# The weighing of x for the state in odd chunks: behind the first pair of history copies on GpSimd instead of in front of it

## The chip, the cores and the metric

One Trainium2 chip, all 8 cores. Each core runs the same program: it works through one prompt of 2048 tokens and through 16 of the 128 sampled tokens. The metric is the device time of the slowest core, in microseconds, and less is better. The engines of a core are named TensorE (PE in the profile, its weight loads PEld), VectorE (DVE), ScalarE (ACT), GpSimd (POOL) and SyncE (SP, which issues DMAs).

## The reference

One layer of a hybrid decoder. What matters here is the state of the scan: per chunk of 128 tokens, x is weighed with `decay_to_end * dt`, multiplied with B into `chunk_states`, and added to the state, which was first multiplied by the chunk's decay. The causal convolution (width 4) needs the last three columns of each channel group from the tile before, its history.

```python
xbc, conv_new = causal_dwconv(xbc, conv_buf, conv_w, conv_b)      # width 4, x/B/C
dt = softplus(dt_raw + dt_bias); a = -exp(a_log)
acum = cumsum(dtc * a)                                            # per chunk of 128
y_diag = einsum('bclsgr,bcsgrp->bclgrp', cb * decay * dtc, xc)
decay_to_end = exp(acum[:, :, -1:] - acum)
chunk_states = einsum('bclgn,bclgr,bclgrp->bcgrpn', bc, decay_to_end * dtc, xc)
h = exp(acum[:, :, -1]) * h + chunk_states                        # chunk by chunk
y_off = einsum('bclgn,bcgrpn,bclgr->bclgrp', cc, h_in, exp(acum))
y = rmsnorm((y_diag + y_off + d_skip * xs) * silu(z)); m = pool_mixer(v)
x = x + concat(y, m) @ w_out
x = x + (silu(gate) * val) @ w_down                               # ConvFFN, width 3
```

For the sampled tokens the state is read from memory, updated with one token and stored: `h = dec * h + dt * x * B`, `y = sum(h * C)`.

## The kernel before

The program has three stages: the sampled tokens' projections, then the mixer over the prompt (projections, convolution, scan, pooling, output projection), then the ConvFFN. The change lies in the mixer, which takes its tokens in 16 chunks of 128 (`NCH`), two to a tile of 256. The loop over slots `c` runs from -4 to 16. In slot c the engines work on several things at once: the scan of chunk c, the projections of the next tile (in channel groups of 128, ten per slot, eight of them with a convolution), the output projection of chunk c-2, and a part of the sampled tokens' state.

There is no scheduler. Each engine has its own program, in the order in which its block is written, and semaphores tie them together. So an instruction that waits holds up all that is written behind it on the same engine.

What the engines do in slot c around the change:

- **GpSimd** (the block that calls `state_terms`, `decay_state`, `weigh_x`, `history_save`, `history_load`, `window_sum`, `window_shift`): first the two products of a sampled state step (`state_terms(e, c, 0)`: L1675 with C, L1677 with B), then `decay_state` (L1642, the state H32 times the chunk's decay), and a loop over i from 0 to 9. For each i below 8 it saves the history of group i (`history_save`, L1621, after ScalarE has written the raw group, L1097) and loads the history of group i + 4 (`history_load`, L1616, after VectorE has ended the convolution of group i, since the buffers `Rst` are four). `weigh_x` (L1630) writes `xw`, x of the chunk times its weights. Sums for the pooling windows (L1659) stand at i = 0 to 3, the second sampled state step's products at i = 1, the third's at i = 4.
- **VectorE**: the product of x with D (`y_off`, L1344, three per chunk), the scaled off-diagonal part (L1349), `mix` (L1365, six per chunk, the decay matrix times C·B), `gated` (L1392), the residual of chunk c-2 (L1434, two halves), `conv` on pairs of groups (L1383, six instructions for two groups), `state_step` (L1522 sums GpSimd's product over the state, L1524 updates), `window_mean` (L1507), `state_add` (L1426), and `y_evict` (L1417). Its second `state_step` stands behind `conv` of groups 0 and 1 and in front of the second residual; `window_mean` and `conv` of groups 2 and 3 follow.
- **TensorE**: `ydiag_mm` k (L817) needs `mix` k; `state_mm` 0 and 1 (L831) need `xw`, and the second half also the second residual of chunk c-2, because they share a bank. Behind them stand the gate's projection (`gate_mm`, L751) and groups 4 and on (`group_mm`, L738).
- **ScalarE**: `decay_exp` (L1078), the copies of the projected groups (`group_tap`, L1097 and L1100), SiLU of groups (L1126) and gate (L1199), and norms.

Sampled state steps exist in slots -3 to 12, three per slot. Projections of a next tile exist up to slot 13.

Of the kernel before, what the change touches and what calls it, by code (L numbers as in the profile page):

```python
# [61 lines left out]
def build_pass(table):  # L62
# [212 lines left out]
    def load_up(e, b):  # L275
        lo, hi = UPB[b]
        e.dma_start(out=up_view[b], in_=w_up_v[:, :, lo * 128:hi * 128]).then_inc(*w_up_in[b].did())
# [61 lines left out]
    with nc.Block() as block:  # L339
# [119 lines left out]
        def _(e):  # L459
# [6 lines left out]
            for i, (dst, pieces) in enumerate(vec_pieces):  # L466
                e.wait_ge(*vec_tr.after(i))
                e.tensor_copy(dst, ps[:, 7, 0:sum(n for _, n in pieces)]).then_inc(*const_dve.did("vec", i))
# [58 lines left out]
        def _(e):  # L527
            e.wait_ge(*const_made.after("ident"))
            for i, (dst, pieces) in enumerate(vec_pieces):
                rows = sum(n for _, n in pieces)  # L530
                e.wait_ge(*vec_in[i].total())
                if i:
                    e.wait_ge(*const_dve.after("vec", i - 1))
                e.transpose(ps[:, 7, 0:rows], stage_v[0:rows, :], ident[0:rows, 0:rows]).then_inc(*vec_tr.did(i))
# [134 lines left out]
    def heads(v, n):  # L669
        return bc(v.unsqueeze(2), [128, n, P])  # L670

    def is_chunk(c):
        return 0 <= c < NCH
# [5 lines left out]
    def next_tile(c):  # L679

        t = c // 2 + 1
        return t if 0 <= t < NT1 else None
# [27 lines left out]
    def wait(e, sig, *event):  # L710

        if event in sig.table:
            e.wait_ge(*sig.after(*event))
# [11 lines left out]
    with nc.Block() as block:  # L725
# [883 lines left out]
        def history_load(e, n):  # L1609
            if not 0 <= n < 16 * NT1:  # L1610
                return
            wait(e, conv_dve, n - 4, 2)
            wait(e, conv_pool, n - 4, "save")
            wait(e, conv_pool, n - 16, "save")
            wait(e, init_pool, "halo")
            e.tensor_copy(Rst[n % 4][:, 0:3], halo[:, CONV_ORDER[n % 16], :]).then_inc(*conv_pool.did(n, "load"))  # L1616

        def history_save(e, n):
            wait(e, conv_act, n, "raw")
            e.wait_ge(*conv_pool.after(n, "load"))  # L1620
            e.tensor_copy(halo[:, CONV_ORDER[n % 16], :], Rst[n % 4][:, T1:T1 + 3]).then_inc(*conv_pool.did(n, "save"))  # L1621

        def weigh_x(e, c):
            if not is_chunk(c):
                return
            t, j = c // 2, c % 2
            wait(e, ssd_dve, t, "w2")
            wait(e, chan_act, t, "tok", 2)
            wait(e, ssd_mm, c - 1, "state", 1)
            e.tensor_tensor(xw[:].rearrange("p (h d) -> p h d", h=H), x_tok[t % 2][:, j, :].rearrange("p (h d) -> p h d", h=H),  # L1630
                            heads(w2[t % 2][:, j * H:(j + 1) * H], H), ALU.mult).then_inc(*ssd_pool.did(c, "xw"))

        def decay_state(e, c):
            if not is_chunk(c):
                return
            t, j = c // 2, c % 2
            wait(e, ssd_act, t, "cdecH")
            wait(e, ssd_dve, c - 1, "state", 1)
            wait(e, ssd_act, c - 1, "H16")
            wait(e, init_pool, "H32")  # L1640
            Hv = H32[:].rearrange("p (h d) -> p h d", d=P)
            e.tensor_tensor(Hv, Hv, heads(cdecH[t % 2][:, j, :], 12), ALU.mult).then_inc(*ssd_pool.did(c, "decay"))  # L1642

        def window_sum(e, c, n):

            g, step, lo, src, dst = SUMS[n]
            if not is_chunk(c) or c % 2 != g // 2:
                return
            t = c // 2
            wait(e, proj_free, "g", 2 * t - 2 + g // 2, 8 + g % 2)  # L1650
            if g >= 2:
                wait(e, win_dve, t, 1, "m")
            else:
                wait(e, win_dve, *((t - 1, 2, "m") if g == 0 else (t - 1,)))
            if step > 1:
                e.wait_ge(*win_pool.after(t, "sum", n - 1))
            else:
                wait(e, win_pool, t, "shift", g)
            e.tensor_tensor(dst[:, lo:L], src[:, lo:L], src[:, lo - step:L - step], ALU.add).then_inc(*win_pool.did(t, "sum", n))  # L1659

        def window_shift(e, c, g):

            t = next_tile(c)
            if t is None or t == 0 or c % 2 != g // 2:
                return
            wait(e, win_dve, *((t - 1, g, "m") if g < 3 else (t - 1,)))
            wait(e, win_pool, t - 1, "sum", LASTSUM[g])
            e.tensor_copy(V[:, g, 0:15], V[:, g, T1:T1 + 15]).then_inc(*win_pool.did(t, "shift", g))

        def state_terms(e, c, k):  # L1670
            for i in steps(c)[k:k + 1]:
                s, rows = step_rows(i)
                e.wait_ge(*h_ld[i % 2].after(i))
                wait(e, h_dve, i - 1, "y")
                e.tensor_tensor(Pb, Hs[i % 2], bc(C_r[:].unsqueeze(1), [128, PC, NST]), ALU.mult).then_inc(*h_pool.did(i, "hc"))  # L1675
                wait(e, h_dve, i - 1, "h")
                e.tensor_tensor(Tb, bc(dtx_r[:, s, rows].unsqueeze(2), [128, PC, NST]), bc(B_r[:].unsqueeze(1), [128, PC, NST]),  # L1677
                                ALU.mult).then_inc(*h_pool.did(i, "xb"))

        @block.gpsimd  # L1680
        def _(e):
            e.memset(halo[:], 0.0).then_inc(*init_pool.did("halo"))
            e.memset(V[:], 0.0).then_inc(*init_pool.did("V"))
            for i in range(2):
                e.memset(Cz[i][:], 0.0).then_inc(*init_pool.did(*(("Cz",) if i else ("Cz", 0))))
            for i in range(2):
                e.memset(Bz[i][:], 0.0).then_inc(*init_pool.did(*(("Bz",) if i else ("Bz", 0))))
            e.memset(H32[:], 0.0).then_inc(*init_pool.did("H32"))
            e.memset(H16[:], 0.0).then_inc(*init_pool.did("H16"))
            for n in range(4):  # L1690
                history_load(e, n)
            for c in SLOTS:
                t = next_tile(c)
                state_terms(e, c, 0)
                if not is_chunk(c) and t is None:
                    state_terms(e, c, 1)
                    state_terms(e, c, 2)
                    continue
                j = c % 2
                n0 = 16 * t + 8 * j if t is not None else 0  # L1700
                ng = 8 if t is not None else 0
                decay_state(e, c)
                if j:
                    weigh_x(e, c)
                for i in range(10):
                    if i < ng:
                        history_save(e, n0 + i)
                        history_load(e, n0 + i + 4)
                    if i == 0 and j == 0:
                        weigh_x(e, c)  # L1710
                    if i == 0 and c == NCH - 2:
                        load_up(e, 2)
                    elif i == 0 and c == NCH - 1:
                        wait(e, proj_mm, "z", NCH - 2, 2)
                        load_up(e, 5)
                    if i == 1:
                        state_terms(e, c, 1)
                    elif i == 4:
                        state_terms(e, c, 2)
                    for n in ((0, 3, 4), (1, 2, 5), (6, 7), (8, 9), (), (), (), (), (), ())[i]:  # L1720
                        window_sum(e, c, n)
                    if i == 5:
                        window_shift(e, c, 0)
                        window_shift(e, c, 2)
                    elif i == 7:
                        window_shift(e, c, 1)
                        window_shift(e, c, 3)
                if c == NCH - 3:
                    wait(e, proj_mm, "g", NCH - 3, 9)
                    wait(e, dt_mm, NT1 - 1, "dt")  # L1730
                    load_up(e, 0)
                    load_up(e, 1)
                elif c == NCH - 2:
                    load_up(e, 3)
                    load_up(e, 4)
                elif c == NCH - 1:
                    load_up(e, 6)
                    load_up(e, 7)

            wait(e, out_mm, NCH - 1, 1)  # L1740
            for b in range(UP_EARLY, len(UPB)):
                load_up(e, b)
# [546 lines left out]
```

## Time and profile before

| what | us |
|---|---|
| median of the two runs shown | 1447.59 (1410.55 and 1484.64) |
| the profiled execution, own time | 1392.85 |
| its span (slowest core, first to last instruction) | 1391.3 |
| spans of the 8 cores | 1384.6 to 1391.3 |
| granted TensorE clock, mean, of the cores | 0.941 to 0.950 of full speed |
| PE busy | 1110.8 (80%) |
| DVE busy | 903.6 (65%) |
| ACT busy | 848.0 (61%) |
| POOL busy | 445.0 (32%) |
| L1630, the weighing of x, 16 times | 46.1, mean 2878 ns |

The span is that of one execution on core 6. A row of a timeline gives the start of an instruction (or of several like ones merged, with their number behind an x), its length in us, the engine and the line, and in brackets how long the engine stood idle before it and whose work ended the wait. The engines run side by side, so an engine's busy time costs the kernel something only where another waits for it. In the pages of this profile, buffer numbers are left out of names (Rst for Rst0 to Rst3).

### The profile page before, as it was taken

The page shows a single profiled execution, that of the slowest core. Times are in us where ns is not written, and L with a number is a line of the kernel's source. Part 1 is how long each engine was busy: PE and PEld are TensorE (multiplying, and loading weights), DVE is VectorE, ACT ScalarE, POOL GpSimd, SP SyncE. Part 2 cuts the span into 40 slices and gives each one's busy share as a digit, 9 for nine tenths or more (in the row PEclk, how much of TensorE's full clock was granted, in tenths as well). Part 3 has the DMA queues.
Part 4 walks back from the last instruction along what each step waited for, and adds up shares of the span by engine and source line. Part 5 has one row for each costly group of instructions (what it writes and reads, how often), then busy time and mean ns, then how long its engine had stood idle before and what let it go on. Part 6 is the DMA issues. An engine that isn't in the chain of part 4 may idle for free. (4 is left out here: it accounts for less than half of the span.)

```text
span 1391.3 us, 29708 instructions; the slowest of 8 cores (1384.6 to 1391.3 us)
## 1 busy us (share of the span) xinstructions
PE 1110.8 (80%) x7767; PEld 640.6 (46%) x7767; DVE 903.6 (65%) x1735; ACT 848.0 (61%) x1866; POOL 445.0 (32%) x935
## 2 busy tenths in 40 slices
PE   0243777878888888888888684799999999999997
PEld 0222455555555555555555341344444444445543
DVE  0123578787686878778778631597499379638862
ACT  1024677667667676667768431588398478737751
POOL 6003233343243334334324401473055045203310
PEclk9975899999998999999999987799999999999999
DMA  8982111121111121101115955960310130030002
GB/s 143 158 141 84 46 39 39 47 70 62 37 64 58 59 70 62 66 35 69 47 55 100 192 117 86 178 100 16 115 53 1 61 122 1 17 119 11 32 21 97
DMA packets 55880, 100.62 MB, mean 72 GB/s; under 512 B 8257, under 2 KB 35833, under 8 KB 55604
## 3 DMA queue, kind: packets, MB, share of 16 engines
q0 software_dynamic: 20832, 30.07, 14.7%
q1 hardware_dynamic: 34788, 67.58, 14.7%
q8 instruction: 67, 1.10, 0.3%
q10 hardware_dynamic: 96, 1.08, 0.3%
q14 instruction: 97, 0.79, 0.2%
HBM read 104.09 MB, written 25.76 MB: 93 GB/s over the span
## 5 line engine op out<-in xcount | busy, mean ns | idle before, releaser
L2177 PE MATMUL ps<-hnA,WA 128*128 128x512 bf16 x1408 | 313.1, 383 | 30.6 <-PEq L725 26.5
L1938 DVE SCALAR_TENSOR_TENSOR A<-R,vecB,A 128x512 f32<-128x512 f32 x352 | 243.4, 747 | 62.0 <-ACT A L2081 55.0
L2177 PEld LDWEIGHTS ps<-hnA,WA 128*128 128x128 bf16 x1408 | 137.0, 99 | 195.9 <-issue 38.5
L738 PE MATMUL ps<-hnA,WA 128*128 128x256 bf16 x1280 | 174.8, 283 | 34.1 <-ACT zy L1199 20.1
L1383 DVE SCALAR_TENSOR_TENSOR Acc<-Rst,vecA,Acc 128x256 f32<-128x256 f32 x384 | 164.4, 493 | 29.4 <-ACT Acc L1100 20.4
L2064 POOL COPY halo<-R 128x2 f32<-128x2 f32 x176 | 81.7, 464 | 289.1 <-ACT R L2080 284.2
L1993 PE MATMUL ps<-w_dn_sb,actT 128*128 128x512 bf16 x704 | 155.4, 379 | 1.6 <-DVE actT L1929 1.6
L738 PEld LDWEIGHTS ps<-hnA,WA 128*128 128x128 bf16 x1280 | 124.7, 101 | 68.3 <-issue 44.9
L1616 POOL COPY Rst<-halo 128x3 f32<-128x3 f32 x128 | 31.1, 245 | 341.8 <-DVE Acc L1383 326.3
L2080 ACT ACTIVATE R<-ps 128x512 f32<-128x512 f32 x176 | 105.1, 597 | 54.9 <-PE ps L2177 41.8
L2081 ACT ACTIVATE A<-ps,vecB 128x512 f32<-128x512 f32 x176 | 136.0, 773 | 0.0
L1078 ACT ACTIVATE EM<-ps,nacum 128x128 bf16<-128x128 f32 x384 | 107.9, 387 | 0.4 <-PE ps L773 0.2
L1993 PEld LDWEIGHTS ps<-w_dn_sb,actT 128*128 128x128 bf16 x704 | 68.6, 98 | 83.5 <-issue 4.4
L870 PE MATMUL ps<-WA,ycatS 128*128 128x512 bf16 x384 | 103.7, 394 | 0.2
L751 PE MATMUL ps<-WA,hnA 128*128 128x512 bf16 x384 | 100.6, 409 | 0.2 <-ACT Acc L1100 0.2
L1955 DVE TENSOR_TENSOR WA<-ps,WA 128x512 f32<-128x512 f32 (+1 forms) x34 | 23.1, 690 | 104.9 <-DMA WA<-x2s 57.2
L771 PE MATMUL ps<-tri,dtA 128*128 128x128 bf16 x384 | 69.7, 221 | 26.1 <-ACT EM L1078 23.9
L2061 POOL COPY R<-halo 128x2 f32<-128x2 f32 x176 | 78.9, 448 | 0.8 <-POOL halo L2064 0.2
L1097 ACT ACTIVATE Rst<-ps 128x256 f32<-128x256 f32 x128 | 49.1, 383 | 42.0 <-PE ps L738 34.8
L1199 ACT ACTIVATE zy<-ps 128x512 f32<-128x512 f32 x48 | 28.3, 590 | 73.3 <-PE ps L751 73.3
L1126 ACT ACTIVATE xc<-Acc,vecA 128x256 bf16<-128x256 f32 x96 | 44.9, 502 | 43.3 <-DVE Acc L1383 43.2
L772 PE MATMUL ps<-tri,dtA 128*128 128x128 bf16 x384 | 69.8, 221 | 0.0
(260 smaller groups left out, 2019.8 us busy)
## 6 DMA issues: line engine op xcount, KB each, us to landing
WA<-w_up POOLq DMA_DIRECT2D x10, 1024.0 KB, 17.9
xin<-x_p SPq DMA_DIRECT2D x16, 512.0 KB, 4.1
xres<-x_p SPq DMA_DIRECT2D x16, 512.0 KB, 4.6
x2s<-xres SPq DMA_DIRECT2D x16, 512.0 KB, 2.7
WA<-x2s SPq DMA_DIRECT2D x16, 512.0 KB, 4.0
y_p<-WA SPq DMA_DIRECT2D x16, 512.0 KB, 2.7
Hs<-st_ssm SPq DMA_DIRECT2D x48, 128.0 KB, 2.1
ssm_s<-Hs SPq DMA_DIRECT2D x48, 128.0 KB, 1.7
```

The costliest lines, as they stand in the source:

```text
L738: m = e.matmul(ps[:, bank, 0:T1], w_x_sb[:, kc, col:col + 128], hnT[t % 2][:, kc, :], start=kc == 0, stop=kc == 7)
L751: m = e.matmul(ps[:, bank, :], hnT[t % 2][:, kc, j * 128:(j + 1) * 128], w_z_sb[:, kc, b * 512:(b + 1) * 512], start=kc == 0, stop=kc == 7)
L870: m = e.matmul(ps[:, 6 + hh, :], lhs, w_out_sb[:, kc, hh * 512:(hh + 1) * 512], start=kc == 0, stop=kc == 15)
L1078: m = e.activation(EM[(6 * c + k) % 4][:, h % 4, :], ps[:, 2 + k % 2, (h % 4) * 128:(h % 4 + 1) * 128], AF.Exp, bias=nacum[t % 2][:, hj:hj ...
L1383: e.scalar_tensor_tensor(Acc[n % 6], Rst[n % 4][:, k:k + T1], cw(k, CONV_ORDER[n % 16]), Acc[n % 6], ALU.mult, ALU.add).then_inc(*conv_dve ...
L1938: e.scalar_tensor_tensor(At(half, fc), Rt(half, fc)[:, k:k + T2], fw(k, cc), At(half, fc), ALU.mult, ALU.add).then_inc(*up_dve.did(t, fc, ...
L1993: m = e.matmul(ps[0:n, b, :], actT[:, fc, j * 128:j * 128 + n] if j < SJ else actS[:, fc, :], w_dn_sb[:, fc, hh * 512:(hh + 1) * 512], sta ...
L2061: e.tensor_copy(Rt(half, fc)[:, 0:2], halo2[:, cc, :]).then_inc(*up_pool.did(t, fc, half, "load"))
L2064: e.tensor_copy(halo2[:, cc, :], Rt(half, fc)[:, T2:T2 + 2]).then_inc(*up_pool.did(t, fc, half, "save"))
L2080: e.activation(Rt(half, fc)[:, 2:2 + T2], accp, AF.Copy).then_inc(*up_act.did(t, fc, half, "raw"))
L2081: e.activation(At(half, fc), accp, AF.Identity, scale=fw(2, cc), bias=fb(cc)).then_inc(*up_act.did(t, fc, half, "tap"))
L2177: m = e.matmul(ps[:, 2 * half + fc % 2, :].rearrange("p (a b) -> p a b", a=2), w_up_of(kc, cc), hnA[:, :, kc, :], start=kc == 0, stop=kc == 7)
```

## The change

In every slot, `weigh_x` now stands in the loop at i = 0, behind `history_save` of group 0 and `history_load` of group 4. Before, this was so in even slots only, and in odd slots it stood between `decay_state` and the loop.

```diff
@@ -1700,13 +1700,11 @@
                 n0 = 16 * t + 8 * j if t is not None else 0
                 ng = 8 if t is not None else 0
                 decay_state(e, c)
-                if j:
-                    weigh_x(e, c)
                 for i in range(10):
                     if i < ng:
                         history_save(e, n0 + i)
                         history_load(e, n0 + i + 4)
-                    if i == 0 and j == 0:
+                    if i == 0:
                         weigh_x(e, c)
                     if i == 0 and c == NCH - 2:
                         load_up(e, 2)
```

On GpSimd, in the six odd slots 1 to 11, the difference is this piece (L1677 is the end of the first sampled state step, L1642 the decay of the state, L1621 the save of group 0's history, L1616 the load of group 4's):

```order
 L1677 TENSOR_TENSOR Hs<-dtx_r,B_r 128x256
 L1642 TENSOR_TENSOR H<-H,cdecH 128x768
-L1630 TENSOR_TENSOR xw<-x_tok,w 128x1536
-L1621 COPY halo<-Rst 128x3
-L1616 COPY Rst<-halo 128x3
+L1621 COPY halo<-Rst 128x3
+L1616 COPY Rst<-halo 128x3
+L1630 TENSOR_TENSOR xw<-x_tok,w 128x1536
 L1659 TENSOR_TENSOR SA<-V 128x270
 L1659 TENSOR_TENSOR SB<-SA 128x268
```

The weighing has moved past one save and one load; the two window sums and everything behind them keep their order. What follows it in the changed kernel, again in an odd slot with sampled state steps, from the load of group 4 to the second step's products (L1675 and L1677) and the window sum that the second `window_mean` of the slot reads:

```order
L1616 COPY Rst<-halo 128x3
L1630 TENSOR_TENSOR xw<-x_tok,w 128x1536
L1659 TENSOR_TENSOR SA<-V 128x270
L1659 TENSOR_TENSOR SB<-SA 128x268
L1621 COPY halo<-Rst 128x3
L1616 COPY Rst<-halo 128x3
L1675 TENSOR_TENSOR Hs<-Hs,C_r 128x256
L1677 TENSOR_TENSOR Hs<-dtx_r,B_r 128x256
L1659 TENSOR_TENSOR SA<-SB 128x264
```

The weighing is now the first of these after the load; the sampled products stand five instructions behind it. In slot 13, which has no sampled state step (L1668 shifts the pooling's input and ends slot 12), the piece is:

```order
 L1668 COPY V<-V 128x15
 L1642 TENSOR_TENSOR H<-H,cdecH 128x768
-L1630 TENSOR_TENSOR xw<-x_tok,w 128x1536
-L1621 COPY halo<-Rst 128x3
-L1616 COPY Rst<-halo 128x3
+L1621 COPY halo<-Rst 128x3
+L1616 COPY Rst<-halo 128x3
+L1630 TENSOR_TENSOR xw<-x_tok,w 128x1536
 L1659 TENSOR_TENSOR SA<-V 128x270
 L1659 TENSOR_TENSOR SB<-SA 128x268
```

In slot 15 there are no projections of a next tile and so no history copies, and the order stays as it was. No instruction is added or taken out, and nothing moves on the other engines.

## Rows read from the trace of the kernel before

**Rows 1.** The page: busy time of each engine, its share of the span, its instructions.

```profile
PE 1110.8 (80%) x7767; PEld 640.6 (46%) x7767; DVE 903.6 (65%) x1735; ACT 848.0 (61%) x1866; POOL 445.0 (32%) x935
```

**Rows 2.** Two stretches: us, busy us (instructions) of each engine, clock, DMA, GB/s.

```profile
110.00:830.00 720.00, 570.82 (x4781) 382.12 (x4782) 521.86 (x1152) 484.40 (x1238) 250.38 (x499) 0.93 0.25 67
...
830.00:1391.00 561.00, 513.62 (x2721) 242.83 (x2718) 366.09 (x540) 345.50 (x598) 167.36 (x379) 0.96 0.26 65
```

**Rows 3.** Waits from 270 to 830 us: who <- whom, total us, times, longest.

```profile
DVE y_r L1522 <- POOL Hs L1675: 54.6, 22, 5.2
...
PE ps L831 <- DVE xres L1434: 24.0, 11, 3.2
...
PE ps L817 <- DVE EM L1365: 18.2, 18, 2.5
```

**Rows 4.** Timeline, start of chunk 7: start us, us, engine, line, operation [idle before <- releaser].

```profile
470.85 2.94 POOL L1630 TENSOR_TENSOR xw<-x_tok,w 128x1536 bf16<-128x1536 bf16 x1
...
471.09 3.25 DVE L1344 TENSOR_TENSOR xD<-x_tok,D 128x512 bf16<-128x512 bf16 x1
...
474.11 0.28 POOL L1621 COPY halo<-Rst 128x3 f32<-128x3 f32 x1 [0.32 <-ACT Rst L1097]
...
474.86 0.48 DVE L1365 TENSOR_TENSOR EM<-EM,CBsb 128x256 bf16<-128x256 bf16 x2
...
475.49 0.28 PE L817 MATMUL ps<-x_tok,EM 128*128 128x64 bf16 x4 [1.49 <-DVE EM L1365]
```

**Rows 5.** Timeline, the product with D at the start of chunk 6.

```profile
428.12 0.69 DVE L1344 TENSOR_TENSOR xD<-x_tok,D 128x512 bf16<-128x512 bf16 x1
```

**Rows 6.** Timeline, middle of chunk 7.

```profile
485.71 0.18 POOL L1616 COPY Rst<-halo 128x3 f32<-128x3 f32 x1 [11.32 <-DVE Acc L1383]
...
487.91 0.72 POOL L1675 TENSOR_TENSOR Hs<-Hs,C_r 128x256 f32<-128x256 f32 x1
...
488.74 0.42 DVE L1522 TENSOR_REDUCE y_r<-Hs 128x4 f32<-128x256 f32 x1 [2.95 <-POOL Hs L1675]
...
491.24 0.49 PE L831 MATMUL ps<-xw,Bz 128*128 128x384 bf16 x2 [1.23 <-DVE xres L1434]
...
497.61 3.31 DVE L1383 SCALAR_TENSOR_TENSOR Acc<-Rst,vecA,Acc 128x256 f32<-128x256 f32 x6
```

**Rows 7.** Timeline, middle of chunk 6.

```profile
443.67 2.76 POOL L1630 TENSOR_TENSOR xw<-x_tok,w 128x1536 bf16<-128x1536 bf16 x1
...
448.42 0.42 DVE L1522 TENSOR_REDUCE y_r<-Hs 128x4 f32<-128x256 f32 x1 [4.90 <-POOL Hs L1675]
...
450.93 0.80 PE L831 MATMUL ps<-xw,Bz 128*128 128x384 bf16 x2 [2.92 <-DVE xres L1434]
...
451.52 2.97 PE L751 MATMUL ps<-WA,hnA 128*128 128x512 bf16 x8
```

**Rows 8.** The stretch from 451 to 454 us of chunk 6, columns as in group 2.

```profile
451.00:454.00 3.00, 3.00 (x9) 1.14 (x10) 3.00 (x8) 0.26 (x1) 0.00 (x0) 0.55 0.56 218
```

**Rows 9.** Timeline, VectorE's sums of the sampled state in chunks 6 and 8, a product in 8.

```profile
461.35 0.42 DVE L1522 TENSOR_REDUCE y_r<-Hs 128x4 f32<-128x256 f32 x1 [0.92 <-POOL Hs L1675]
...
531.04 0.42 DVE L1522 TENSOR_REDUCE y_r<-Hs 128x4 f32<-128x256 f32 x1 [4.90 <-POOL Hs L1675]
...
533.56 0.49 PE L831 MATMUL ps<-xw,Bz 128*128 128x384 bf16 x2 [2.91 <-DVE xres L1434]
...
542.62 0.42 DVE L1522 TENSOR_REDUCE y_r<-Hs 128x4 f32<-128x256 f32 x1 [0.92 <-POOL Hs L1675]
```

**Rows 10.** Timeline, chunk 13, which has no sampled state step.

```profile
721.95 0.28 PE L817 MATMUL ps<-x_tok,EM 128*128 128x64 bf16 x4 [1.03 <-DVE EM L1365]
...
734.44 0.62 POOL L1659 TENSOR_TENSOR SA<-SB 128x264 f32<-128x264 f32 x1
...
737.31 2.07 DVE L1383 SCALAR_TENSOR_TENSOR Acc<-Rst,vecA,Acc 128x256 f32<-128x256 f32 x5 [1.24 <-ACT Acc L1100]
```

**Rows 11.** Timeline, TensorE at the start of chunk 1.

```profile
225.42 0.28 PE L817 MATMUL ps<-x_tok,EM 128*128 128x64 bf16 x4 [0.72 <-DVE EM L1365]
```

## The prediction

> **What bounds the kernel now.** I read the page's busy times first. TensorE is busy 80% of the span and GpSimd 32% [rows 1], so by the shares alone a move on GpSimd should not matter. The table of stretches says where this is too simple. In the mixer, from 110 to 830 us, TensorE is busy 571 of 720 us and VectorE 522, while in the ConvFFN behind it TensorE is busy 514 of 561 us [rows 2]. The mixer is a ring of engines that wait for one another, 16 chunks of some 41 us each (531.04 - 448.42 = 82.6 us for two [rows 7, 9]), and the change touches only it. The list of waits then names who waits for whom. Two waits matter: VectorE for GpSimd's products of the sampled state, 54.6 us in 22 times, and TensorE for VectorE's residual, 24.0 us in 11 times. The second is the first passed on, since the residual (L1434) stands right behind the sampled state step (L1522) on VectorE. A third, TensorE for VectorE's `mix`, 18.2 us in 18 times, belongs to the place that the weighing leaves [rows 3]. Last I read the timelines of an odd and an even chunk side by side, because the even chunks already have the order that the odd ones get.
>
> **What the old place costs.** In chunk 7 the weighing runs on GpSimd from 470.85 for 2.94 us. VectorE's product with D starts at 471.09 and takes 3.25 us, until GpSimd has ended [rows 4]. The same instruction takes 0.69 us where GpSimd reads nothing beside it [rows 5]. So VectorE loses 3.25 - 0.69 = 2.56 us. It is not all on the path: what follows is the second `mix` at 474.86, for which TensorE's second diagonal product waits 1.49 us [rows 4]. That wait is what the removal can return to TensorE. I find it as 1.49 us in chunks 3, 5, 7 and 9, a little more in 11, less in 13 (1.03) and in 1 (0.72) [rows 4, 10, 11]. TensorE's next group then comes earlier, and so do ScalarE's exponentials, VectorE's last two `mix` and the convolution of groups 0 and 1. I take the 1.49 us and not 2.56, since the path to this convolution goes through TensorE and ScalarE, and VectorE's lost time counts only where they wait for it. The save of group 0's history is no gain: it starts at 474.11 after a wait for ScalarE's copy, with the weighing already over [rows 4].
>
> **What the new place costs.** GpSimd's load of group 4's history waits for the end of the convolution of groups 0 and 1: it starts at 485.71 after 11.32 us of idle time. From there GpSimd runs two window sums, a save and a load, and reaches the sampled product at 487.91. VectorE stands idle 2.95 us for it, and TensorE 1.23 us for the residual behind it [rows 6]. This is the same within 0.1 us in chunks 3, 5, 7, 9 and 11. The weighing now goes between the load and the window sums. In chunk 6, where it is there already, it takes 2.76 us, VectorE waits 4.90 us and TensorE 2.92 us [rows 7]; an even chunk has one window sum less at this point. So in odd chunks VectorE's wait becomes 2.95 + 2.76 = 5.71 us, and TensorE's 1.23 + 2.76 = 3.99 us. Nothing hides it: VectorE has the step in hand, behind it are the residual, the gate product, the evictions and the convolution of groups 2 and 3, and TensorE's whole second half of the slot (gate, groups 4 to 9) is behind the state product. `xw` itself is in time: ready at about 485.9 + 2.8 = 488.7, while the first state product stands at 491.24 - 1.23 - 0.49 = 489.5.
>
> **The clock.** A longer stop of TensorE has a second price. Behind the 2.92 us wait of chunk 6 the state product took 0.80 us, and the gate's eight matmuls 2.97 us [rows 7], and the granted clock from 451 to 454 us was 0.55, that is, mostly the lower of the two levels, 1.2 GHz [rows 8]. In chunk 8 the same wait left the product at 0.49 us [rows 9]. From one sampled sum to the next took 461.35 - 448.42 = 12.93 us in chunk 6 and 542.62 - 531.04 = 11.58 us in chunk 8 [rows 7, 9]: 1.35 us for a clock that falls. The product took 0.80 in chunks 2, 4, 6, 10 and 12, so a wait of 2.9 us or more nearly always brought it. With 3.99 us odd chunks should show it too, where 1.23 us does not. Its cost there lies between nothing and 1.35 us; I take 0.4, nearer to nothing, because in an odd chunk this part is led by VectorE (its convolution of groups 4 and 5 took 3.31 us beside window sums [rows 6]) and ScalarE's copies come early for it.
>
> **The sum.** Chunks 3, 5, 7, 9 and 11: 2.76 + 0.4 - 1.49 = 1.67 us each, 8.4 us. Chunk 1 has no residual to wait for, but VectorE waits alike: 2.76 - 0.72 = 2.0 us. Chunk 13 has no sampled step. There the delay meets the window sum that the second `window_mean` reads (it runs at 734.44), and the convolution behind that waits 1.24 us for ScalarE anyway [rows 10]: 2.76 - 1.24 - 1.03 = 0.5 us. Together 8.4 + 2.0 + 0.5 = 10.9 us, so 1392.85 + 10.9 = about 1404 us. This stands against the profiled execution's own 1392.85 us (span 1391.3). The two timed runs, 1410.55 and 1484.64, give a median of 1447.59, which lies 4% higher; I do not forecast from it. 2%, about what a measurement of this kernel can tell from no change, would be 28 us.
>
> **Rival A: the old place gives back all of it, and the time stays or falls a little.** If the stall of VectorE at the start counts in full, 2.56 us per chunk return, and with the clock's cost at nothing the sum is 7 x (2.76 - 2.56) = 1.4 us, 1394 us. If besides the convolution of groups 4 and 5 no longer meets the window sums (3.31 us for six instructions [rows 6], where five alone take 2.07 [rows 10], so six 2.48: 0.83 us), it is 7 x (0.20 - 0.83) = -4.4 us, 1388 us, faster than before. It decides by one point: whether the convolution of groups 0 and 1 starts more than 2.76 us earlier within the slot. For it speaks the size of the stall, against it TensorE's wait of only 1.49 us, and that the window sums keep their distance to this convolution. The Trainium skill, page "SBUF — State Buffer", section "Who interferes with whom", says that a VectorE instruction with two inputs in SBUF and a GpSimd instruction that reads SBUF exclude each other for the whole instruction, whoever came first; by that rule the stalled time is returned whole, since at the new place VectorE is waiting or reads PSUM, and the time would be this rival's 1394 us.
>
> **Rival B: the clock's fall costs in full and little comes back.** 2.76 + 1.35 - 0.72 = 3.39 us in six chunks, and 0.5 in the last: 20.8 us, 1414 us. With nothing back it is 7 x (2.76 + 1.35) = 28.8 us, 1422 us, slower by 2%. For it speaks the fall in five of six even chunks; against it, that in odd chunks ScalarE and TensorE have time in hand there.
>
> **Rival C: the move is hidden.** If the time lies with ScalarE or the DMA, 1393 us. Against it, VectorE's and TensorE's waits at this point are passed on in every chunk [rows 3].
>
> **How the numbers follow.** My forecast, slower by 4 to 18 us (1397 to 1411), gets 0.60. Rival A with C, from 1386 to 1396, gets 0.20, B 0.16, and 0.04 is left for what I don't see. The predicted time is 1404 us. The range is 1389 to 1422, from A to the end of B. Faster by over 2% would need 28 us back from stalls that hold 7 x 2.56 = 17.9 us in all: 0.02. Slower by over 2% is the far end of B and more: 0.10. The rest, 0.88, is within 2%.
>
> **What the profile afterwards would show.** The product with D at 0.7 us in odd chunks; TensorE's wait for `mix` there gone; VectorE's wait for the sampled product near 5.7 us and TensorE's for the residual near 4.0 us in chunks 3 to 11; state products of 0.8 us behind it, and a granted clock that dips there; chunks 3 to 11 each longer by 1 to 3 us, the ConvFFN unchanged. I am wrong if the wait of VectorE stays near 3 us, if the convolution of groups 0 and 1 comes 2.5 us earlier, or if slots keep their length although the waits have grown.

## The result, and the profile after

| | before | after |
|---|---|---|
| median of the timed runs, us | 1396.8 (42 runs) | 1409.36 (43 runs) |
| ratio, 95% interval | | 1.0074 (1.0056 to 1.0093) |
| profiled execution, own time | 1392.85 | 1406.46 |
| its span | 1391.3 | 1404.9 |
| spans of the 8 cores | 1384.6 to 1391.3 | 1389.5 to 1404.9 |
| mean granted clock, of the cores | 0.941 to 0.950 | 0.935 to 0.945 |

The changed kernel is slower by 0.74%, 10.3 us of 1396.8. Nearly half of the changed kernel's runs, and the one of 1484.64 us shown ahead, took longer with a lower granted clock on some cores; the ratio leaves such runs out and the medians in the table do not, so these lie 12.6 us apart.

The two stretches of the changed kernel, columns as in group 2 (the slot loop moved by about 10 us, and so did the borders):

```profile
110.00:840.00 730.00, 576.54 (x4779) 382.31 (x4780) 504.15 (x1152) 483.80 (x1237) 247.07 (x494) 0.92 0.24 65
840.00:1404.00 564.00, 514.42 (x2723) 243.13 (x2720) 365.79 (x540) 345.46 (x598) 167.56 (x379) 0.96 0.26 65
```

Against [rows 2] VectorE is busy 18 us less in the mixer, though it does the same instructions, and the mixer is nevertheless longer. Where the time went, the waits of the changed kernel from 270 to 840 us show, which answer to [rows 3]:

```profile
DVE y_r L1522 <- POOL Hs L1675: 68.5, 22, 6.0
...
PE ps L831 <- DVE xres L1434: 37.0, 11, 4.0
...
PE ps L817 <- DVE EM L1365: 10.4, 14, 2.5
```

VectorE waits 13.9 us more for GpSimd, TensorE 13.0 us more for VectorE's residual, and 7.8 us less for its `mix`.

The start of chunk 7 in the changed kernel, as in [rows 4]:

```profile
474.38 0.68 DVE L1344 TENSOR_TENSOR xD<-x_tok,D 128x512 bf16<-128x512 bf16 x1
...
475.59 0.48 DVE L1365 TENSOR_TENSOR EM<-EM,CBsb 128x256 bf16<-128x256 bf16 x2
...
477.13 0.28 PE L817 MATMUL ps<-x_tok,EM 128*128 128x64 bf16 x4
```

The product with D takes 0.68 us instead of 3.25, and the second diagonal product on TensorE no longer waits. The middle of the same chunk, as in [rows 6]:

```profile
487.36 0.19 POOL L1616 COPY Rst<-halo 128x3 f32<-128x3 f32 x1 [9.77 <-DVE Acc L1383]
487.59 2.77 POOL L1630 TENSOR_TENSOR xw<-x_tok,w 128x1536 bf16<-128x1536 bf16 x1
...
492.29 0.73 POOL L1675 TENSOR_TENSOR Hs<-Hs,C_r 128x256 f32<-128x256 f32 x1
...
493.12 0.42 DVE L1522 TENSOR_REDUCE y_r<-Hs 128x4 f32<-128x256 f32 x1 [5.68 <-POOL Hs L1675]
...
495.62 0.80 PE L831 MATMUL ps<-xw,Bz 128*128 128x384 bf16 x2 [3.74 <-DVE xres L1434]
...
496.21 3.62 PE L751 MATMUL ps<-WA,hnA 128*128 128x512 bf16 x8
...
503.42 0.56 DVE L1383 SCALAR_TENSOR_TENSOR Acc<-Rst,vecA,Acc 128x256 f32<-128x256 f32 x1 [1.08 <-ACT Acc L1100]
504.85 2.06 DVE L1383 SCALAR_TENSOR_TENSOR Acc<-Rst,vecA,Acc 128x256 f32<-128x256 f32 x5 [0.87 <-ACT Acc L1100]
```

The wait of VectorE is 5.68 us (2.95 before), that of TensorE 3.74 (1.23 before), and the state product behind it takes 0.80 us instead of 0.49. The gate's eight matmuls take 3.62 us. The last two rows are the convolution of groups 4 and 5, which ran without a wait before and now waits 1.08 and 0.87 us for ScalarE's copies of groups that TensorE delivers late. The stretch behind TensorE's wait shows the clock (columns as in group 2):

```profile
496.00:499.00 3.00, 3.00 (x9) 1.11 (x8) 2.92 (x8) 0.00 (x0) 0.00 (x0) 0.50 0.53 208
```

A granted clock of 0.50 is the lower level, 1.2 GHz, for all of it.

From the timelines of the slowest core I take the length of each chunk, from VectorE's first product with D (L1344) to that of the next chunk, in us. In chunk 7 of the kernel before, for example, it starts at 467.76 and in chunk 8 at 510.75, so 42.99. "Mixer" is the sum from chunk 1 to chunk 14:

| kernel | chunks 3, 5, 7, 9, mean | 1 | 11 | 13 | even, 2 to 12, mean | mixer |
|---|---|---|---|---|---|---|
| before | 43.08 | 42.57 | 42.56 | 38.66 | 40.03 | 567.0 |
| after | 45.50 | 43.52 | 43.65 | 38.88 | 39.61 | 578.0 |

These are two single cores, and single cores are not alike: in the kernel before the mixer took 561.9 to 563.5 us on six of them and 567.0 on two, of which the slowest is one. So I take the same lengths as means over all eight cores of each profiled execution. "Clock fell" counts the chunks, of 48 even (2 to 12) and 48 odd ones (1 to 11), in which the granted clock was below 0.9 over the 4 us from the start of the second state product:

| kernel, mean of 8 cores | 3, 5, 7, 9 | 1 | 11 | 13 | even | 14 | mixer | clock fell, even | odd |
|---|---|---|---|---|---|---|---|---|---|
| before | 42.92 | 42.96 | 42.70 | 38.69 | 39.35 | 31.74 | 563.9 | 28 | 0 |
| after | 45.24 | 43.47 | 43.72 | 38.95 | 39.30 | 32.24 | 575.2 | 29 | 40 |
| both places | 46.48 | 46.21 | 46.17 | 40.74 | 39.17 | 31.61 | 585.7 | 26 | 40 |
| neither place | 41.90 | 41.12 | 41.93 | 38.23 | 39.90 | 32.09 | 560.4 | 43 | 0 |
| TensorE kept busy | 44.45 | 43.74 | 43.47 | 38.96 | 39.48 | 32.30 | 573.1 | 31 | 0 |
| sampled products first | 40.92 | 40.74 | 40.75 | 39.08 | 39.19 | 32.31 | 551.7 | 22 | 0 |
| between, odd slots only | 42.20 | 42.51 | 42.27 | 39.17 | 39.82 | 32.23 | 563.9 | 44 | 0 |

The last five kernels are those of the experiments below. By these means the odd chunks lose 4 x 2.32 + 0.51 + 1.02 + 0.26 = 11.1 us, the even ones keep their length (39.35 and 39.30), and the mixer is 11.3 us longer of 11.4 us of span (the mean of the cores' spans went from 1387.3 to 1398.7). The slowest cores alone would say that even chunks gained 0.42 us each; over all cores they did not, and their clock fell as often as before.

### The profile page after: what moved, and what is told of

Same layout as the page of the kernel before. It is cut to its first block and busy times, and to the rows that moved or that the text cites. A ratio compares the mean times of both kernels' runs of the same rounds, so it can differ in the third digit from the quotient of the medians.

```text
span 1404.9 us, 29708 instructions; the slowest of 8 cores (1389.5 to 1404.9 us)
## 1 busy us (share of the span) xinstructions
PE 1116.5 (79%) x7767; PEld 640.9 (46%) x7767; DVE 885.5 (63%) x1735; ACT 848.7 (60%) x1866; POOL 443.5 (32%) x935
## 3 DMA queue, kind: packets, MB, share of 16 engines
q10 hardware_dynamic: 96, 1.08, 0.3%
## 5 line engine op out<-in xcount | busy, mean ns | idle before, releaser
L1383 DVE SCALAR_TENSOR_TENSOR Acc<-Rst,vecA,Acc 128x256 f32<-128x256 f32 x384 | 161.3, 484 | 32.4 <-ACT Acc L1100 24.3
L738 PEld LDWEIGHTS ps<-hnA,WA 128*128 128x128 bf16 x1280 | 124.3, 101 | 61.3 <-issue 38.4
L1616 POOL COPY Rst<-halo 128x3 f32<-128x3 f32 x128 | 31.2, 246 | 336.8 <-DVE Acc L1383 321.3
L751 PE MATMUL ps<-WA,hnA 128*128 128x512 bf16 x384 | 106.3, 426 | 0.2 <-ACT Acc L1100 0.2
L771 PE MATMUL ps<-tri,dtA 128*128 128x128 bf16 x384 | 68.8, 219 | 28.4 <-ACT EM L1078 26.0
L1522 DVE TENSOR_REDUCE y_r<-Hs 128x4 f32<-128x256 f32 x48 | 20.0, 416 | 92.6 <-POOL Hs L1675 92.6
L773 PE MATMUL ps<-negtri,identb 128*128 128x128 bf16 x384 | 68.9, 220 | 0.0
```

The source lines that it names most:

```text
L738: m = e.matmul(ps[:, bank, 0:T1], w_x_sb[:, kc, col:col + 128], hnT[t % 2][:, kc, :], start=kc == 0, stop=kc == 7)
L751: m = e.matmul(ps[:, bank, :], hnT[t % 2][:, kc, j * 128:(j + 1) * 128], w_z_sb[:, kc, b * 512:(b + 1) * 512], start=kc == 0, stop=kc == 7)
L1383: e.scalar_tensor_tensor(Acc[n % 6], Rst[n % 4][:, k:k + T1], cw(k, CONV_ORDER[n % 16]), Acc[n % 6], ALU.mult, ALU.add).then_inc(*conv_dve ...
```

## The experiments

All have ratios to the kernel before on the same chip, with the 95% interval. Lengths of chunks are those of the slowest core where nothing else is said. In the diffs, `weigh_x(e, c)` is the moved call, and `...` stands for lines left out. The first two diffs are against the kernel before, and the runs hold the two halves of the change apart; the others are against the changed kernel where nothing else is said.

**Both places: the weighing twice.**

```diff
                 decay_state(e, c)
-                if j:
-                    weigh_x(e, c)
+                if j and c < NCH - 1:
+                    weigh_x(e, c, first=True)     # writes xw, signals nothing that is waited for
...
-                    if i == 0 and j == 0:
+                    if i == 0:
                         weigh_x(e, c)
```

> The kernel before, with the weighing done twice in slots 1 to 13 (odd): once in front of the history copies as before, and once more, with the same result, behind the first pair as in the changed kernel. So it keeps the collision at the start and adds the work in the middle: the new place's cost without the old place's gain. If the collision at the old place costs about 1.6 us per odd chunk, as TensorE's vanished wait for mix says (convolution of groups 0 and 1 at +13.93 us of the slot in the changed kernel, +15.57 before), this run is slower than the changed kernel by 7 x 1.5 = 11 us: ratio to before 1.0074 + 0.008 = 1.015, odd chunks near 47 us, VectorE's wait for the sampled product 5.7 us. If the collision costs nothing on the path, it is at 1.0074 like the changed kernel. If it costs its whole 2.56 us, 1.020.

Measured: 1.0167 (1.0150 to 1.0184), 1419.55 us. Chunks 3 to 9 take 46.44 us, chunk 1 46.43, chunk 11 46.05, the mixer 584.7. By the ratios it is 0.93%, 13 us, slower than the changed kernel, which says that the old place had a price; VectorE's wait is 5.68 us, as expected. In chunk 7, TensorE's second state product:

```profile
504.31 0.48 PE L831 MATMUL ps<-xw,Bz 128*128 128x384 bf16 x2 [3.96 <-DVE xres L1434]
```

**Neither place: no weighing in odd slots.**

```diff
-                if j:
+                if j and c == NCH - 1:
                     weigh_x(e, c)
```

> The kernel before without any weighing of x in slots 1 to 13 (odd); the state product reads what is there from the even chunk. Left out is that part of the computation, so its time is that of both places empty. By my reading it gives the old place's price alone: 7 x 1.5 = 10.5 us less than before, ratio 0.9925, odd chunks of 41.2 us instead of 42.8, VectorE's product with D 0.7 us, the wait for the sampled product still 2.95 us. If VectorE's whole stall of 2.56 us were on the path, 18 us less, 0.987. If it were hidden, 1.000.

This kernel leaves out the weighing in slots 1 to 13, and its output is not that of the reference. Measured: 0.9962 (0.9948 to 0.9976), half of what I expected. Chunks 3 to 9 take 41.73 us, chunk 1 40.52, the mixer 559.4. By the means of eight cores, the old place cost 42.92 - 41.90 = 1.02 us of chunk length in chunks 3 to 9, and the new place 45.24 - 41.90 = 3.34 us. The run of both places gives 46.48 - 45.24 = 1.24 us for the old and 46.48 - 42.92 = 3.56 for the new. (From the slowest cores alone the old place comes out at 1.35 and 0.94, the new one at 3.77 and 3.36.) The stall of VectorE's product is gone here too, but not its whole 2.56 us comes back.

Half of the gain expected is missing for a second reason, which the table of means shows: the clock fell in 43 of the 48 even chunks here, in 28 before, and an even chunk with the clock fallen is 1.65 us longer (40.03 against 38.38 us in the kernel before). The even chunks took 39.90 us instead of 39.35, six times 0.55 us. Why their clock fell more often is open.

**The clock: TensorE kept busy in the wait.** The changed kernel, with the first state product computed ten times in chunks 3 to 11.

```diff
-            for a in range(2):
+            for a in range(2 * (10 if jj == 0 and c % 2 and 3 <= c <= 11 else 1)):
+                a = a % 2
                 g = 2 * jj + a
```

> The changed kernel with TensorE kept busy in odd chunks 3 to 11: the first state product (two matmuls) is computed ten times instead of once, with the same result, about 3.3 us of matmuls in a wait of 3.7 us. If the fall of the clock behind that wait costs about 1.5 us a chunk (odd chunks are 2.6 to 2.8 us longer than before, while the shift at the sampled product is only 1.1 us), five chunks give back 5 x 1.4 = 7 us: ratio to before 1.0025, the product behind the wait 0.49 us and the gate's matmuls 1.89 us in odd chunks, odd chunks near 44.0 us. If the clock costs nothing here and the rest comes from GpSimd's work colliding later, the ratio stays 1.0074.

Measured: 1.0060 (1.0047 to 1.0073), 1404.89 us. The rows of chunk 7 (the edit moved this line from 831 to 832):

```profile
496.19 3.41 PE L832 MATMUL ps<-xw,Bz 128*128 128x384 bf16 x20
...
500.42 0.49 PE L832 MATMUL ps<-xw,Bz 128*128 128x384 bf16 x2 [0.81 <-DVE xres L1435]
500.74 1.89 PE L751 MATMUL ps<-WA,hnA 128*128 128x512 bf16 x8
```

The clock holds, and the gate's matmuls take 1.89 us instead of 3.62. Chunks 3 to 9 take 44.56 us on the slowest core, and VectorE's wait is unchanged. The convolution of groups 4 and 5 runs without a wait again:

```profile
506.78 3.31 DVE L1384 SCALAR_TENSOR_TENSOR Acc<-Rst,vecA,Acc 128x256 f32<-128x256 f32 x6
```

Over eight cores the odd chunks 3 to 9 are 0.79 us shorter (45.24 to 44.45), so the clock's fall is 0.79 of the 2.32 us that they lost. The time moved by about 2 us where I had expected 7: the ratio's interval overlaps that of the changed kernel. The mixer, by the means, is 2.0 us shorter.

**The sampled products first.** The changed kernel, in odd slots with the second sampled step's products in front of the load.

```diff
                     if i < ng:
                         history_save(e, n0 + i)
+                    if i == 0 and j:
+                        state_terms(e, c, 1)
+                    if i < ng:
                         history_load(e, n0 + i + 4)
                     if i == 0:
                         weigh_x(e, c)
...
-                    if i == 1:
+                    if i == 1 and j == 0:
                         state_terms(e, c, 1)
```

> The changed kernel with the products of the second sampled state step in front of history_load of group 4 in odd slots, and so no longer behind the weighing, which stays behind the load. If the changed kernel is slower because the weighing holds up these products, and with them VectorE's step, the residual and TensorE's second state product, then VectorE's wait of 5.7 us goes, and the time falls below before's: odd chunks of 41 to 43 us, ratio 0.995 to 1.001 (the update of the sampled state may now meet the weighing, at up to 2.5 us a chunk). If it is slower because the weighing itself comes too late for the state product, or its collision with what VectorE does there costs as much, the ratio stays at 1.0074.

Measured: 0.9929 (0.9911 to 0.9948), 1386.86 us, just under the range expected, and faster than before with the case's own change still in. Chunks 3 to 9 take 41.15 us. In chunk 7:

```profile
476.14 2.77 POOL L1630 TENSOR_TENSOR xw<-x_tok,w 128x1536 bf16<-128x1536 bf16 x1
476.23 2.95 DVE L1524 SCALAR_TENSOR_TENSOR Hs<-Hs,dec_r 128x256 f32<-128x256 f32 x1
...
479.94 0.90 PE L831 MATMUL ps<-xw,Bz 128*128 128x384 bf16 x4
```

VectorE's update of the sampled state now meets the weighing and takes 2.95 us. Even so the chunk is 4.35 us shorter than in the changed kernel (4.32 over eight cores): it was not the weighing itself that came too late, but what it held up. The run also takes away the wait of 2.95 us that the kernel before had at this point, so its gain over the kernel before is not a gain of the weighing's place.

**Other places for the weighing.** First between save and load, in GpSimd's idle stretch, in all slots:

```diff
                     if i < ng:
                         history_save(e, n0 + i)
+                    if i == 0:
+                        weigh_x(e, c)
+                    if i < ng:
                         history_load(e, n0 + i + 4)
-                    if i == 0:
-                        weigh_x(e, c)
```

> The changed kernel with the weighing, in all slots, between history_save of group 0 and history_load of group 4, that is in GpSimd's idle stretch of 8 to 11 us ahead of the convolution's end. By my reading VectorE's wait for the sampled product falls to 2.1 us in even chunks (4.90 - 2.76) and 2.95 us in odd ones, TensorE's wait for the residual goes below 1.3 us and the clock stays up; the weighing meets mix 2, VectorE's wait for the norm (1.8 us in even chunks) and the scaling behind it, at a price of 0 to 1.5 us. Even chunks -2.5 to -3.5 us, odd chunks -0.5 against before: ratio 0.986 (0.982 to 0.992). The rival, that the work costs VectorE the same 2.6 to 2.8 us wherever it stands, gives 1.000 or more.

Measured: 0.9859 (0.9839 to 0.9879), 1375.52 us. Odd chunks 3 to 9 take 42.37 us, even ones 36.40, the mixer 543.7. Nearly all of it comes from the even slots, which the case's change leaves alone. The same in odd slots only:

```diff
                     if i < ng:
                         history_save(e, n0 + i)
+                    if i == 0 and j:
+                        weigh_x(e, c)
+                    if i < ng:
                         history_load(e, n0 + i + 4)
-                    if i == 0:
+                    if i == 0 and j == 0:
                         weigh_x(e, c)
```

> The weighing between history_save of group 0 and history_load of group 4 in odd slots only; even slots keep the order of before. The one part of the kernel before that the case's change touches, moved by one instruction less. Expected from the run with this place in all slots, whose odd chunks took 41.7 to 42.8 us against 42.6 to 43.7 before: ratio to before 0.998 (0.995 to 1.000). Against the changed kernel (1.0074) this is the price of standing behind the load rather than in front of it: some 9 us for one instruction's order. If instead a weighing that meets mix and the norm's scaling costs the odd chunks as much as behind the load, 1.005 or more.

Measured: 1.0010 (0.9997 to 1.0023); the upper bound I had named is just passed. Chunks 3 to 9 take 42.06 us on the slowest core. By the means of eight cores they are 0.72 us shorter than before, but the even ones are 0.47 us longer, with the clock fallen in 44 of 48 instead of 28, chunks 13 and 14 are 0.5 us longer each, and the mixer is as long as before (563.9 us). Most of the odd chunks' gain was lost to the clock in the even ones; why it fell more often there is open, as above. Against the changed kernel it is 0.6% faster, for one instruction's order.

In front of the history copies in all slots, the opposite of the case's change:

```diff
                 decay_state(e, c)
+                weigh_x(e, c)
...
-                    if i == 0:
-                        weigh_x(e, c)
```

> The opposite of the case's change: the weighing in front of the history copies in all slots, even ones too. If a place behind the load costs about 2.8 us on VectorE and about 1 us by the clock, and a place at the start costs 1.4 to 1.6 us by the collision, then an even chunk gains 2 us and more: its wait for the sampled product falls from 4.90 to 2.1 us, six chunks give -12 to -18 us, ratio 0.989 (0.986 to 0.993). If even chunks suffer more from the collision (mix 2 lies there, and TensorE's third diagonal product waits for it), up to 2.8 us each, the ratio is 1.000.

Measured: 0.9872 (0.9856 to 0.9887), 1377.24 us. Even chunks take 35.93 us (40.03 before), odd ones are as before (43.14). The place that costs an odd chunk 1.0 to 1.2 us seems to cost an even one little: its convolution of groups 0 and 1 starts 13.2 us into the chunk against 12.9, where in odd chunks the difference was 1.64 us. No run without the weighing in even slots shows the price itself. Next, save and load with the weighing between them, and the sampled products behind it, in all slots (the diff is against the run with the weighing between save and load in all slots):

```diff
                     if i == 0:
                         weigh_x(e, c)
+                        state_terms(e, c, 1)
...
-                    if i == 1:
-                        state_terms(e, c, 1)
-                    elif i == 4:
+                    if i == 4:
```

> The weighing between save and load in all slots (0.986) and, right behind it, still in front of the load, also the products of the second sampled state step. They need nothing of the convolution. If the wait of VectorE for them (2.1 to 2.95 us in that run) is on the path, it goes, and 13 chunks give 1.5 to 2.9 us each less what the two products (0.72 and 0.61 us) cost by meeting VectorE: ratio 0.970 (0.963 to 0.980). If GpSimd's order was only ever worth the fall of the clock, which that run no longer had in even chunks, it stays at 0.986.

Measured: 0.9877 (0.9860 to 0.9893), no gain over 0.9859, where I had expected 0.970. VectorE's wait for the sampled product is gone, odd chunks are at 41.40 us, but even ones at 38.26 instead of 36.40. Chunk 8 of this run shows what took its place:

```profile
504.32 2.77 POOL L1630 TENSOR_TENSOR xw<-x_tok,w 128x1536 bf16<-128x1536 bf16 x1
507.05 0.84 POOL L1675 TENSOR_TENSOR Hs<-Hs,C_r 128x256 f32<-128x256 f32 x1
...
506.09 2.70 DVE L1409 TENSOR_SCALAR zy<-zy,ss 128x384 f32<-128x384 f32 x3 [1.84 <-ACT ss L1161]
...
510.47 0.28 PE L817 MATMUL ps<-x_tok,EM 128*128 128x64 bf16 x4 [2.44 <-DVE EM L1365]
```

The scaling by the norm takes 2.70 us beside GpSimd's work, of which the weighing ended at 507.09; in chunk 8 of the run with the weighing alone between save and load it took 1.87 us. In chunk 6 of the kernel before, with nothing of GpSimd's beside it, it took 1.08:

```profile
436.37 1.08 DVE L1409 TENSOR_SCALAR zy<-zy,ss 128x384 f32<-128x384 f32 x3 [1.84 <-ACT ss L1161]
```

Then `mix` is late, TensorE waits 2.44 us for it, and in this chunk the clock falls, now earlier in the chunk: a new wait in the old one's stead.

**Each kind of chunk with its own order.** Even slots with the weighing in front, odd slots between save and load:

```diff
                 decay_state(e, c)
+                if j == 0:
+                    weigh_x(e, c)
...
                     if i < ng:
                         history_save(e, n0 + i)
+                    if i == 0 and j:
+                        weigh_x(e, c)
+                    if i < ng:
                         history_load(e, n0 + i + 4)
-                    if i == 0:
-                        weigh_x(e, c)
```

> The best place for each kind of chunk: the weighing in front of the history copies in even slots (35.9 us a chunk in the run with that place everywhere, against 36.4 us between save and load) and between save and load in odd ones (42.2 us against 43.1 in front). 6 x 0.5 us less than with the place between in all slots: ratio to before 0.984 (0.981 to 0.987). If a chunk's length depends on where its neighbour's work stands, it stays at 0.986 to 0.987.

Measured: 0.9828 (0.9809 to 0.9847), 1373.26 us. And with the sampled products in front of the load too, in odd slots (the diff is against the run just above):

```diff
                     if i == 0 and j:
                         weigh_x(e, c)
+                        state_terms(e, c, 1)
...
-                    if i == 1:
+                    if i == 1 and j == 0:
                         state_terms(e, c, 1)
```

> As the last, and in odd slots also the products of the second sampled state step in front of the load, behind the weighing. With them there in all slots, odd chunks took 41.3 us instead of 42.2 and even ones 38 instead of 36.4, because the products met the norm's scaling and mix came late. So in odd slots alone they should give 0.9 us in six chunks: ratio 0.980 (0.977 to 0.984). If the odd chunks' gain was the even chunks' loss only moved, 0.984.

Measured: 0.9785 (0.9765 to 0.9804), 1366.53 us, odd chunks 3 to 9 at 41.62 us, even ones at 35.95. Last, even slots as in these two, odd slots with the sampled products in front of the load and the weighing behind it:

```diff
                 decay_state(e, c)
+                if j == 0:
+                    weigh_x(e, c)
...
                     if i < ng:
                         history_save(e, n0 + i)
+                    if i == 0 and j:
+                        state_terms(e, c, 1)
+                    if i < ng:
                         history_load(e, n0 + i + 4)
-                    if i == 0:
+                    if i == 0 and j:
                         weigh_x(e, c)
...
-                    if i == 1:
+                    if i == 1 and j == 0:
                         state_terms(e, c, 1)
```

> Even slots with the weighing in front of the history copies (35.9 us a chunk), odd slots as in the run that keeps the case's change but has the sampled products in front of the load (41.1 us in chunks 3 to 9, 40.2 in 1 and 11, against 41.6 and 41.3 with both in front of the load). If the chunks keep these lengths, six odd chunks give some 4 us less than that version (0.9785): ratio to before 0.976 (0.973 to 0.979). If the order in one kind of chunk costs the other kind something, 0.979 to 0.984. Here the weighing behind the load, the case's own change, would be no loss any more.

Measured: 0.9760 (0.9717 to 0.9803), 1366.04 us. The expected value came out, but its interval covers the version before it too; which of the two is the better one is open. Both are some 2% faster than the kernel before (2.15% and 2.4%, the intervals reaching down to just under 2%).

## Why the prediction was right or wrong, point by point

**The figure against the time shown.** The prediction's words said slower by 4 to 18 us, and the kernel became slower by 10.3 us by the ratio and by 13.6 us between the two profiled executions. But the figure of 1404 us, put beside the only median that was known then, 1447.59, is 3% faster. The step that failed is the base of the sum, "This stands against the profiled execution's own 1392.85 us" and "I do not forecast from it": the sum was put on one execution and the median set aside with no account of why they differ by 54.7 us. Neither was right. Over 42 runs the median is 1396.8 us, 4.0 us above the base taken and 50.8 below the median shown, of whose two runs one is the 1484.64 us named above. With 1396.8 us the sum of 10.9 us gives 1407.7, where 1409.36 was measured.

**What bounds the kernel.** Right. GpSimd's order decides although GpSimd is busy 32% of the span: nine of the kernels above differ from the one before only in it, and lie between 0.976 and 1.007.

**The old place.** The stall of 2.56 us is gone as stated (3.25 to 0.68 us), and TensorE's wait for `mix` with it. The term of 1.49 us was near: the convolution of groups 0 and 1 starts 13.93 us into chunks 3 to 9 instead of 15.57, 1.64 us earlier. In chunk length the old place was worth less, 1.02 us by the run without weighing and 1.24 by the run with two, so the term was 0.25 to 0.5 us too large. The choice of TensorE's wait rather than VectorE's stall held. For chunk 1 the term of 0.72 was too small: its convolution starts 12.69 us into the chunk instead of 14.44, and the chunk lost 0.51 us, not 2.0.

**The new place.** VectorE's wait of 5.71 us was forecast, 5.68 measured. TensorE's of 3.99 was forecast, 3.74 measured. The weighing itself took 2.77 us. The run with the sampled products first shows that the cause is what stood behind the weighing on GpSimd.

**The clock.** The direction was right, and the fall came in all 40 of the chunks 3 to 11 where it was expected (0 before). The term was mis-sized: 0.4 us was taken, 0.79 measured by the run that kept TensorE busy. The upper bound of 1.35 us, read from the piece between two sampled sums, was low too: over whole even chunks the fall costs 1.65 us. The reason given, that VectorE leads this part and ScalarE's copies come early, failed: with the lower clock the convolution of groups 4 and 5 waits 1.08 and 0.87 us for these copies, where it had waited for nothing, and with TensorE kept busy it waits for nothing again.

**The sum.** For chunks 3 to 9 it said 1.67 us each and 2.32 came. The new place cost 3.34 to 3.56 us with the clock in it, where 2.76 + 0.4 = 3.16 was taken, and the old place gave back 1.02 to 1.24, where 1.49 was taken; together that is the difference. Chunk 11 lost 1.02, chunk 1 0.51. Chunk 13 was forecast at 0.5 us and lost 0.26; VectorE's new wait is there as described, 2.18 us for the window sum:

```profile
745.14 0.42 DVE L1507 SCALAR_TENSOR_TENSOR mT<-SA,V 128x256 bf16<-128x256 f32 x1 [2.18 <-POOL SA L1659]
```

Together 11.1 us came against 10.9. That the totals agree so closely is partly luck: four chunks were forecast 0.65 us too low each, and chunks 1 and 11 together 2.1 us too high. That even chunks keep their length was silently assumed, and held over eight cores (39.35 and 39.30 us), though not in every kernel (39.90 without the weighing). The forecast that the ConvFFN stays unchanged held: all from the start of chunk 15 on took 606.8 us before and 608.1 after, mean of the cores.

**The rivals.** A, with the Trainium skill's rule (page "SBUF — State Buffer", section "Who interferes with whom") that the two engines' instructions shut each other out for their whole length, fell as to the time: the stall of 2.56 us went, but only 1.02 to 1.24 us of it came back as length of chunks 3 to 9, and their convolution of groups 0 and 1 came 1.64 us earlier, not over 2.76. The rule itself agrees with the rows: 0.68 against 3.25 us for L1344 here, and 2.95 us for L1524 beside the weighing, where its median is 0.49. B, the full clock price with little return, fell too: 1.0074 and not 1.015; the run with both places, where nothing comes back, lies at 1.0167. C, hidden, fell.

## What to carry to other kernels

Look at what is queued behind an instruction, not at how busy its engine is: 2.8 us of GpSimd's work cost 0.3 us in its idle stretch of 10 us (42.20 against 41.90 us without it), and 3.3 us or more behind the one wait that ends it. Two iterations of a loop that look alike may want different orders: the weighing in front of the copies is the best place measured for an even chunk, and not for an odd one. Take a mean over all cores: within one execution the mixer took 561.9 to 567.0 us before and 569.7 to 578.0 after, from core to core, which is as much as the effects that were to be told apart. Before a wait is taken away, ask what its cover hides; the sampled products moved forward were a gain in odd chunks and a loss in even ones.

## What was unexpected of the hardware

The same wait does not always bring the clock down. With waits of 2.9 to 3.3 us in even chunks, it fell in 28 of 48 chunks in the kernel before and in 29 in the changed one, over the eight cores; on the slowest core of each it held in one chunk of six, which is where the prediction's "nearly always" comes from; over all cores that is too strong. The length of the wait does not tell which: of 3.29 us it held, of 2.91 us it fell. An even chunk with the clock kept is 38.4 us long on average, one with it fallen 40.0. Lengths of single chunks therefore differ by 1 to 3 us with no change in the program, and in the changed kernel the cores' spans lie 15 us apart (before 7 us). And a change in odd chunks moved the share in even ones: 28 of 48 became 43 without the weighing and 44 with it between save and load, each with the order in even slots as before. The mean granted clock of those runs says the same, 0.939 in both kernels against 0.946 in the runs of the kernel before beside them.

VectorE's `tensor_scalar` of the norm, which reads one tile of SBUF, was slowed by GpSimd too (2.70 and 1.87 against 1.08 us for three), not only its instructions with two inputs there. The Trainium skill, page "SBUF — State Buffer", section "Who interferes with whom", counts `tensor_scalar` among those that can take the shared pair of ports; the rows agree.
